# V decay scaling of retention on GpSimd, and K preparation of attention head 0 in pairs

## The chip, the cores and the metric

The kernel runs as one program on 8 cores of one Trainium2 chip. Each core computes 2048 of the 16384 output rows (two sequences of 8192, four cores each) and takes all 8192 columns of its sequence as input. There is no exchange between the cores. The metric is the device time in microseconds of the slowest core.

The engines are TensorE (PE), VectorE (DVE), ScalarE (ACT), GpSimd (POOL) and SyncE (SP). Each runs its own list of instructions in program order, and waits on semaphores for what others make.

## The reference, cut to what matters

An encoder block: RMSNorm and a wide input projection, multi-head latent attention (8 heads, keys of 64 + 32, QK-norm and rotary part) beside bidirectional retention (8 heads, keys of 64, values of 128, chunks of 128), a gated merge, and a SwiGLU FFN. What the change touches:

```python
k = rms_norm(k, g_kn)                      # attention: K of each head, normalised over 96 columns
k = concat([k[..., :64], rope(k[..., 64:], positions)])

def step(state, inp):                      # retention, forward; the backward direction is the same, flipped
    qi, ki, vi = inp
    inner = (qi @ ki.T * decay_in) @ vi
    cross = (qi * q_decay) @ state
    new_state = state * chunk_decay + (ki * k_decay).T @ vi
    return new_state, inner + cross
```

The kernel puts k_decay on V instead of K: a chunk of 128 rows has one factor per row (per partition), for each direction.

## The kernel before

All matmul operands are bf16, sums are fp32 in PSUM. PSUM is used as eight banks of 128x512 fp32. The `Buf` objects carry the dependencies: an operation waits for the last writer of what it reads, and for the last writer and all readers of what it writes. PSUM banks are exclusive, so that readers of one bank follow each other too. Tile pools (`RPool`, `PsPool`) hand out their buffers in rotation.

The stages are, in order: the input projections and the retention state of the rows of other cores (to about 940 us); attention (to about 2550); retention (to about 3170); merge and output projection; FFN.

**Attention.** `prep_head(h)` (L759) is a generator that prepares K and Q of a head. For K it runs over 16 blocks of 512 columns. For one block: a matmul makes K in PSUM (L767); VectorE copies it into the fp32 tile `kn` (L769); GpSimd squares it into `sqk` (L771); two matmuls with a matrix of ones sum the squares, those of the rotary part `KRS` too (L777); ScalarE makes 1/sqrt as Ln and Exp (`rstd`, L298 and L300) in the fp32 tile `rk`; VectorE multiplies, into rows 64 to 127 of `Kh` (L783) and rows 0 to 31 (L787). `kn` and `rk` come from `ftmp3` with three buffers (L746), `sqk` from `htmp3` with three. All matmul outputs of the preparation share one bank (`ps_pr`). For heads 1 to 7 the generator is stepped between the score and value matmuls of the head before, and lies beside them. For head 0 it is run through at once (L826), before any scores. The first scores need all of `Kh`.

**Retention.** A loop over 8 heads. For each: four DMAs of weights on GpSimd's queue (`wq_h`, `wg_h` with one buffer each, `wkv_h` with two); small decay tables, among them `scol`, whose three groups of 16 columns are the scales of V; then the **V stage**, 16 chunks t: eight matmuls of 256 columns make K and V of the chunk side by side in one PSUM bank of six (`ps_g`); VectorE multiplies K by the rotary table into `TTt` (L974); ScalarE writes V three times with a scale per partition, `Vt` (L976), `VFt` (L978, forward decay) and `VBt` (L980, backward decay). Then four blocks of 512 columns, each with the projections wq (L1019), wk (L1024) and gate (L1039), and between them steps of the scan. `issue_u(s)` makes the state updates of a step, from `VFt` of chunk s and `VBt` of chunk 15 - s; so the first step needs the last chunk of the V stage. Two VectorE operations (L1002, L1005) carry the states on, and ScalarE copies them to bf16. Then 16 chunks of the output, with a norm at the end of each block of four. The banks of `ps_g` are handed out in rotation to all of these.

Of the kernel before, what the change touches and what calls it, by code (L numbers as in the profile page):

```python
# [10 lines left out]
ALU = mybir.AluOpType  # L11
# [221 lines left out]
def build_nc(debug=False, stop=None):  # L233
# [38 lines left out]
    with P.stack:  # L272
# [485 lines left out]

        def prep_head(h):  # L759
            Kh = Kh2[h % 2]  # L760
            b_Kh = b_Kh2[h % 2]
            Qh = Qh2[h % 2]
            b_Qh = b_Qh2[h % 2]
            for b in range(NB):
                c0 = b * TB
# [179 lines left out]
        for h in range(8):  # L945
# [4 lines left out]
            for (t, bb, d_) in ((wq, b_wq, wqrd), (wg, b_wg, wgrd)):  # L950
# [10 lines left out]
            dve(lambda e: e.tensor_copy(out=scol[:, 0, :], in_=rstd_tm[:, 0:16]), [b_rtm[i] for i in range(NOB)], [b_scol])  # L961
            dve(lambda e: e.tensor_tensor(out=scol[:, 2, :], in0=rstd_tm[:, 0:16], in1=rstd_tm[:, 0:16], op=ALU.mult),
                [b_rtm[i] for i in range(NOB)], [b_scol])
            dve(lambda e, h=h: e.tensor_scalar(out=scol[:, 1, :], in0=scol[:, 2, :], scalar1=dkf[:, h:h + 1], scalar2=0.125,
                                               op0=ALU.mult, op1=ALU.mult), [b_scol, b_dec], [b_scol])
            dve(lambda e, h=h: e.tensor_scalar(out=scol[:, 2, :], in0=scol[:, 2, :], scalar1=dkb[:, h:h + 1], scalar2=0.125,
                                               op0=ALU.mult, op1=ALU.mult), [b_scol, b_dec], [b_scol])
            ps_g = ps_ret
            for t in range(16):
                b = t // 4  # L970
                cs = slice(t * 128, (t + 1) * 128)
                ps, b_ps = ps_g.get1()
                mm(ps[:, 0:256], [(xg_own[:, k, cs], wkv[:, k, :]) for k in range(8)], [b_wk, b_xgown[b]], b_ps)
                dve(lambda e, ps=ps, t=t: e.tensor_tensor(out=TTt[:, t, :], in0=ps[:, 0:128], in1=trigT[:, t, :], op=ALU.mult),  # L974
                    [b_ps, b_trigT[b]], [b_Vt[t]])
                act(lambda e, ps=ps, t=t: e.activation(out=Vt[:, t, :], in_=ps[:, 128:256], func=AF.Copy, scale=scol[:, 0, t:t + 1]),  # L976
                    [b_ps, b_scol], [b_Vt[t]])
                act(lambda e, ps=ps, t=t: e.activation(out=VFt[:, t, :], in_=ps[:, 128:256], func=AF.Copy, scale=scol[:, 1, t:t + 1]),  # L978
                    [b_ps, b_scol], [b_Vt[t]])
                act(lambda e, ps=ps, t=t: e.activation(out=VBt[:, t, :], in_=ps[:, 128:256], func=AF.Copy, scale=scol[:, 2, t:t + 1]),  # L980
                    [b_ps, b_scol], [b_Vt[t]])

            def scans(h=h):
# [6 lines left out]
                def issue_u(s_):  # L990
                    pu, b_pu = ps_g.get1()
                    tf, tb = s_, 15 - s_
                    mm(pu[:, 0:128], [(TTt[:, tf, :], VFt[:, tf, :])], [b_Vt[tf]], b_pu)
                    mm(pu[:, 128:256], [(TTt[:, tb, :], VBt[:, tb, :])], [b_Vt[tb]], b_pu)
                    pus[s_] = (pu, b_pu)
# [324 lines left out]
```

How the kernel before makes its waits and increments, by code:

```python
        def run_engine(ename, eng):  # L159
            known = {}
            for o in prog.ops[ename]:
                waits = [(d.sem, d.val) for d in o.deps]
                if o.is_dma and o.val > 16:
                    waits.append((o.sem, o.val - 16))
                for (s, v) in waits:
                    key = id(s)
                    if known.get(key, 0) >= v:
                        continue
                    eng.wait_ge(s, v)
                    known[key] = v
                if o.fn is None:
                    continue
                ins = o.fn(eng)
                if o.is_dma:
                    ins.then_inc(o.sem, 16)
                elif o.signal:
                    ins.then_inc(o.sem, 1)
```

## Time and profile before

| | us |
|---|---|
| timed runs | 4391.49, 4125.77 |
| their median | 4258.63 |
| profiled execution | 4131.65 |
| its span, slowest core (1) | 4130.1 |
| spans of the eight cores | 4110.1 to 4130.1 |
| mean granted TensorE clock of the cores | 0.870 to 0.876 |

The profiled execution is described by a page (busy time of each engine, the span in forty slices, the costliest groups of instructions) and a trace that can be asked for groups, for stretches of time and for single instructions. All times in it are counted from the start of the span. In a timeline row, what stands in brackets at the end is the time for which the engine sat idle just before the instruction, and what it waited for. A group's row ends in the same way, summed. Matmul durations are modelled to the end of the pipeline, and overlap with the next; how often a matmul starts is read from their starts.

### The profile page before, as it was taken

The page shows a single profiled execution, that of the slowest core. Times are in us where ns is not written, and L with a number is a line of the kernel's source. Part 1 is how long each engine was busy: PE and PEld are TensorE (multiplying, and loading weights), DVE is VectorE, ACT ScalarE, POOL GpSimd, SP SyncE. Part 2 cuts the span into 40 slices and gives each one's busy share as a digit, 9 for nine tenths or more (in the row PEclk, how much of TensorE's full clock was granted, in tenths as well). Part 3 has the DMA queues.
Part 4 walks back from the last instruction along what each step waited for, and adds up shares of the span by engine and source line. Part 5 has one row for each costly group of instructions (what it writes and reads, how often), then busy time and mean ns, then how long its engine had stood idle before and what let it go on. Part 6 is the DMA issues. An engine that isn't in the chain of part 4 may idle for free.

```text
span 4130.1 us, 53935 instructions; the slowest of 8 cores (4110.1 to 4130.1 us)
## 1 busy us (share of the span) xinstructions
PE 3062.5 (74%) x14528; PEld 1328.4 (32%) x14528; DVE 1598.5 (39%) x2799; ACT 1898.8 (46%) x2882; POOL 321.8 (8%) x348
## 2 busy tenths in 40 slices
PE   1666687882387877878788795777775677759999
PEld 0222233340133333333333232434332233324444
DVE  1444455553333333333333314454553233332233
ACT  2333322211287878778787784656554111110100
POOL 0000000000111111111111100000000111011110
PEclk9788898895599999999899997888987878979999
DMA  4111101100000000000000000010011765376445
GB/s 78 41 41 51 52 26 37 41 14 8 0 1 1 1 1 1 1 1 1 1 1 1 1 1 11 11 21 11 11 21 38 91 87 89 70 131 86 56 40 108
DMA packets 199887, 132.67 MB, mean 32 GB/s; under 512 B 159380, under 2 KB 159636, under 8 KB 198952
## 3 DMA queue, kind: packets, MB, share of 16 engines
q0 software_dynamic: 156656, 53.62, 12.3%
q1 hardware_dynamic: 42936, 75.61, 6.5%
q8 instruction: 125, 2.05, 0.2%
q14 instruction: 170, 1.39, 0.1%
HBM read 166.03 MB, written 16.78 MB: 44 GB/s over the span
## 4 chain that ended last, share of the span: by engine, by line
PE 58%; DVE 13%; ACT 10%; DMA 9%; issue 8%; POOL 2%; DVEq 0%; SPq 0%; ACTq 0%; POOLq 0%
PE psum L292 47%; PE psum L859 10%; DMA xs<-xT 4%; ACT pt L856 3%; DVE ftmp L863 3%; DMA wgt<-wgate 1%; ACT ftmp L298 1%; ACT L298 1%; POOL htmp L797 1%; DVE Vh L823 1%; ACT VFt L978 1%; ACT Vt L976 1%; DMA xs<-x1s 1%; ACT ftmp L300 1%; ACT sq L516 1%
## 5 line engine op out<-in xcount | busy, mean ns | idle before, releaser
L856 ACT ACTIVATE pt<-psum 128x1024 bf16<-128x1024 f32 x1024 | 960.5, 1046 | 247.6 <-PE psum L292 246.3
L859 PE MATMUL psum<-pt,Vh 128*128 128x512 bf16 x2048 | 634.9, 393 | 147.3 <-ACT pt L856 56.2
L292 PE MATMUL psum<-Qh,Kh 128*128 128x512 bf16 x2048 | 638.3, 396 | 0.0
L292 PE MATMUL psum<-x1n,wgu 128*128 128x512 bf16 x1408 | 312.5, 386 | 39.8 <-DMA xs<-x1s 29.5
L859 PEld LDWEIGHTS psum<-pt,Vh 128*128 128x128 bf16 x2048 | 185.5, 99 | 458.2 <-issue 335.4
L783 DVE SCALAR_TENSOR_TENSOR Kh<-ftmp,gkaug,ftmp 64x512 bf16<-64x512 f32 x128 | 96.2, 752 | 497.4 <-ACT ftmp L300 496.9
L292 PEld LDWEIGHTS psum<-Qh,Kh 128*128 128x128 bf16 x2048 | 196.7, 101 | 258.1 <-issue 63.1
L298 ACT ACTIVATE ftmp<-psum,eps_t 128x512 f32<-128x512 f32 x212 | 149.5, 705 | 180.5 <-PE psum L292 179.8
L292 PE MATMUL psum<-wkall,xgb 128*128 128x512 bf16 x768 | 221.7, 435 | 0.0
L1208 ACT ACTIVATE ftmp<-psum 128x512 f32<-128x512 f32 x88 | 52.5, 597 | 367.7 <-PE psum L292 367.7
L771 POOL TENSOR_TENSOR htmp<-ftmp 64x512 bf16<-64x512 f32 x128 | 132.8, 1037 | 970.6 <-PE psum L292 568.7
L292 PEld LDWEIGHTS psum<-x1n,wgu 128*128 128x128 bf16 x1408 | 139.3, 99 | 212.7 <-issue 52.1
L292 PE MATMUL psum<-wvall,xgb 128*128 128x512 bf16 x768 | 192.2, 388 | 0.0
L292 PE MATMUL psum<-sq,ones_bf 128*128 128x512 bf16 x128 | 55.7, 615 | 176.1 <-ACT sq L516 176.1
L863 DVE RECIPROCAL ftmp<-psum 64x512 f32<-64x512 f32 x32 | 107.5, 3360 | 173.7 <-PE psum L859 169.0
L292 PE MATMUL psum<-htmp,ones_bf 64*128 64x512 bf16 (+1 forms) x184 | 82.5, 453 | 101.1 <-POOL htmp L771 75.3
L292 PE MATMUL psum<-wkv_h,xg_own 128*128 128x256 bf16 x1024 | 141.1, 295 | 16.8 <-ACT VBt L980 4.8
L292 PE MATMUL psum<-actT,wdn 128*128 128x512 bf16 x704 | 152.4, 379 | 0.0
L1209 DVE TENSOR_TENSOR actT<-psum,ftmp 128x512 bf16<-128x512 f32 x88 | 60.7, 692 | 236.9 <-PE psum L292 236.9
L300 ACT ACTIVATE ftmp<-ftmp 128x512 f32<-128x512 f32 x212 | 133.4, 629 | 19.7 <-ACT ftmp L298 0.4
L516 ACT ACTIVATE sq<-xs 128x512 bf16<-128x512 f32 x128 | 80.3, 628 | 108.5 <-DMA xs<-xT 103.8
L482 ACT ACT_TABLE_LOAD x29 | 37.2, 1283 | 194.0 <-DVE ftmp L480 194.0
(259 smaller groups left out, 4176.4 us busy)
## 6 DMA issues: line engine op xcount, KB each, us to landing
xs<-xT SPq DMA_DIRECT2D x160, 256.0 KB, 3.0
wgt<-wgate POOLq DMA_DIRECT2D x64, 256.0 KB, 5.0
xs<-x1s SPq DMA_DIRECT2D x64, 256.0 KB, 6.7
wgu<-wgu POOLq DMA_DIRECT2D x44, 256.0 KB, 5.6
x1s<-x1t SPq DMA_DIRECT2D x32, 256.0 KB, 3.1
yT<-ftmp SPq DMA_DIRECT2D x32, 256.0 KB, 3.4
wdn<-wdown POOLq DMA_DIRECT2D x16, 224.0 KB, 6.8
wkall<-wkall POOLq DMA_DIRECT2D x1, 2048.0 KB, 20.5
```

The lines of the kernel that those rows point to most:

```text
L292: P.op("pe", lambda e, l=l, r=r, i=i: e.matmul(out, lhsT=l, rhs=r, start=(i == 0), stop=(i == n - 1)), reads, [wbuf])
L298: act(lambda e: e.activation(out=out, in_=ps_in, func=AF.Ln, scale=1.0 / n, bias=eps_t[0:ps_in.shape[0], eps:eps + 1]), list(reads) + [b_e ...
L300: act(lambda e: e.activation(out=out, in_=out, func=AF.Exp, scale=-0.5), [wbuf], [wbuf])
L516: act(lambda e, xs=xs, sq=sq, k=k: e.activation(out=sq[:, k, :], in_=xs[:], func=AF.Square), [b_xs], [b_sq])
L771: pool(lambda e, sqk=sqk, kn=kn: e.tensor_tensor(out=sqk[64:128, :], in0=kn[64:128, :], in1=kn[64:128, :], op=ALU.mult), [b_kn], [b_sqk])
L783: dve(lambda e, kn=kn, rk=rk, c0=c0, Kh=Kh: e.scalar_tensor_tensor(out=Kh[64:128, c0:c0 + TB], in0=kn[64:128, :], scalar=gkaug[64:128, 0:1 ...
L797: pool(lambda e, sqq=sqq, qa=qa: e.tensor_tensor(out=sqq[:], in0=qa[:], in1=qa[:], op=ALU.mult), [b_qa], [b_sqq])
L856: act(lambda e, pt=pt, sc=sc: e.activation(out=pt[:], in_=sc[:], func=AF.Exp), [b_s0, b_s1], [b_pt])
L859: P.op("pe", lambda e, po=po, kt=kt, pt=pt, i=i: e.matmul(po, lhsT=Vh[:, kt, :], rhs=pt[:, i * 512:(i + 1) * 512], start=(kt == 0), stop=( ...
L863: dve(lambda e, rec=rec, po=po: e.reciprocal(out=rec[0:64, :], in_=po[64:128, :]), [b_po], [b_rec])
L1208: act(lambda e, gt=gt, pg=pg: e.activation(out=gt[:], in_=pg, func=AF.Silu), [b_pg], [b_gt])
L1209: dve(lambda e, gt=gt, pu=pu, ci=ci, c0=c0: e.tensor_tensor(out=actT[:, ci, c0:c0 + TB], in0=pu, in1=gt[:], op=ALU.mult), [b_pu, b_gt], [b ...
```

## The change

Three edits. The first: K of head 0 is prepared by a new function, `prep_k_pairs`, two blocks at a time and with the outputs in the six banks that later hold the scores; Q of head 0 is still prepared by `prep_head`. The second: `VFt` and `VBt` are written by GpSimd from `Vt`, no longer by ScalarE from PSUM, with a `Buf` of their own per chunk. The third follows from it: since `Vt` already holds one factor of `rstd`, the scales in `scol` hold one less, and the operation that squared it is gone.

```diff
+        def prep_k_pairs(h):
+            Kh = Kh2[h % 2]
+            b_Kh = b_Kh2[h % 2]
+            psp = PsPool(pairs[0:3])
+            for b0 in range(0, NB, 2):
+                st = []
+                for b in (b0, b0 + 1):
+                    c0 = b * TB
+                    ps, b_ps = psp.get1()
+                    mm(ps, [(wkvbk[:, h, :], ckvn[:, c0:c0 + TB])], [b_w3, b_ckvn[b]], b_ps)
+                    kn, b_kn = f_pool.get()
+                    dve(... tensor_copy(out=kn[64:128, :], in_=ps[64:128, :]), [b_ps], [b_kn])
+                    sqk, b_sqk = h_pool.get()
+                    pool(... tensor_tensor(out=sqk[64:128, :], in0=kn[64:128, :], in1=kn[64:128, :], op=ALU.mult), [b_kn], [b_sqk])
+                    st.append((b, c0, kn, b_kn, sqk, b_sqk))
+                st2 = []
+                for (b, c0, kn, b_kn, sqk, b_sqk) in st:
+                    ps2, b_ps2 = psp.get1()
+                    mm(ps2, [(ones_bf[64:128, :], sqk[64:128, :]), (ones_bf[32:64, :], KRS[32:64, c0:c0 + TB])],
+                       [b_sqk, b_KRS[b], b_const], b_ps2)
+                    st2.append((b, c0, kn, b_kn, ps2, b_ps2))
+                for (b, c0, kn, b_kn, ps2, b_ps2) in st2:
+                    rk, b_rk = f_pool.get()
+                    rstd(rk[:], ps2, 96.0, 0, [b_ps2], b_rk)
+                    dve(... Kh[64:128, c0:c0 + TB] = kn * gkaug * rk, as L783)
+                    dve(... Kh[0:32, c0:c0 + TB] = KRS * rk, as L787)
-        for _ in prep_head(0):
+        prep_k_pairs(0)
+        for _ in prep_head(0, skip_k=True):
             pass
...
+        b_VF = [Buf("VF%d" % i) for i in range(16)]
+        b_VB = [Buf("VB%d" % i) for i in range(16)]
...
-            dve(... tensor_tensor(out=scol[:, 2, :], in0=rstd_tm[:, 0:16], in1=rstd_tm[:, 0:16], op=ALU.mult), ...)
-            dve(... tensor_scalar(out=scol[:, 1, :], in0=scol[:, 2, :], scalar1=dkf[:, h:h + 1], scalar2=0.125, ...), ...)
-            dve(... tensor_scalar(out=scol[:, 2, :], in0=scol[:, 2, :], scalar1=dkb[:, h:h + 1], scalar2=0.125, ...), ...)
+            dve(... tensor_scalar(out=scol[:, 1, :], in0=rstd_tm[:, 0:16], scalar1=dkf[:, h:h + 1], scalar2=0.125, ...), ...)
+            dve(... tensor_scalar(out=scol[:, 2, :], in0=rstd_tm[:, 0:16], scalar1=dkb[:, h:h + 1], scalar2=0.125, ...), ...)
...
-                act(... activation(out=VFt[:, t, :], in_=ps[:, 128:256], func=AF.Copy, scale=scol[:, 1, t:t + 1]), [b_ps, b_scol], [b_Vt[t]])
-                act(... activation(out=VBt[:, t, :], in_=ps[:, 128:256], func=AF.Copy, scale=scol[:, 2, t:t + 1]), [b_ps, b_scol], [b_Vt[t]])
+                pool(... tensor_scalar(out=VFt[:, t, :], in0=Vt[:, t, :], scalar1=scol[:, 1, t:t + 1], scalar2=None, op0=ALU.mult), [b_Vt[t], b_scol], [b_VF[t]])
+                pool(... tensor_scalar(out=VBt[:, t, :], in0=Vt[:, t, :], scalar1=scol[:, 2, t:t + 1], scalar2=None, op0=ALU.mult), [b_Vt[t], b_scol], [b_VB[t]])
...
-                    mm(pu[:, 0:128], [(TTt[:, tf, :], VFt[:, tf, :])], [b_Vt[tf]], b_pu)
-                    mm(pu[:, 128:256], [(TTt[:, tb, :], VBt[:, tb, :])], [b_Vt[tb]], b_pu)
+                    mm(pu[:, 0:128], [(TTt[:, tf, :], VFt[:, tf, :])], [b_Vt[tf], b_VF[tf]], b_pu)
+                    mm(pu[:, 128:256], [(TTt[:, tb, :], VBt[:, tb, :])], [b_Vt[tb], b_VB[tb]], b_pu)
```

## Rows read from the trace of the kernel before

**Rows 1.** The page: busy time of each engine, TensorE clock in forty slices.

```profile
PE 3062.5 (74%) x14528; PEld 1328.4 (32%) x14528; DVE 1598.5 (39%) x2799; ACT 1898.8 (46%) x2882; POOL 321.8 (8%) x348
...
PEclk9788898895599999999899997888987878979999
```

**Rows 2.** Groups, head-0 K preparation (979 to 1082 us): busy, mean, idle, releaser.

```profile
L771 POOL TENSOR_TENSOR htmp<-ftmp 64x512 bf16<-64x512 f32 x16 | 16.6, 1037 | 102.0 <-DVE ftmp L769 102.0
L783 DVE SCALAR_TENSOR_TENSOR Kh<-ftmp,gkaug,ftmp 64x512 bf16<-64x512 f32 x15 | 11.3, 752 | 65.9 <-ACT ftmp L300 65.9
```

**Rows 3.** Timeline: first, one middle and last K block: start, duration us, engine.

```profile
985.00 0.75 DVE L783 SCALAR_TENSOR_TENSOR Kh<-ftmp,gkaug,ftmp 64x512 bf16<-64x512 f32 x1 [5.45 <-ACT ftmp L300]
...
1052.24 0.69 DVE L769 COPY ftmp<-psum 64x512 f32<-64x512 f32 x1
1053.27 1.04 POOL L771 TENSOR_TENSOR htmp<-ftmp 64x512 bf16<-64x512 f32 x1 [5.56 <-DVE ftmp L769]
...
1054.55 0.58 PE L292 MATMUL psum<-htmp,ones_bf 64*128 64x512 bf16 x1 [3.97 <-POOL htmp L771]
...
1055.77 0.69 ACT L298 ACTIVATE ftmp<-psum,eps_t 128x512 f32<-128x512 f32 x1 [5.19 <-PE psum L292]
...
1056.55 0.63 ACT L300 ACTIVATE ftmp<-ftmp 128x512 f32<-128x512 f32 x1
...
1057.28 0.75 DVE L783 SCALAR_TENSOR_TENSOR Kh<-ftmp,gkaug,ftmp 64x512 bf16<-64x512 f32 x1 [4.34 <-ACT ftmp L300]
...
1058.13 0.68 DVE L787 TENSOR_TENSOR Kh<-KRS,ftmp 32x512 bf16<-32x512 bf16 x1
1058.85 0.69 DVE L769 COPY ftmp<-psum 64x512 f32<-64x512 f32 x1
1083.68 0.75 DVE L783 SCALAR_TENSOR_TENSOR Kh<-ftmp,gkaug,ftmp 64x512 bf16<-64x512 f32 x1 [4.34 <-ACT ftmp L300]
```

**Rows 4.** Windows, V stages of retention heads 2, 3; after POOL: granted clock, DMA.

```profile
2721.34:2740.47 19.13, 17.84 (x129) 13.21 (x128) 7.61 (x26) 14.64 (x40) 0.00 (x0) 0.86 0.00 1
2796.10:2815.07 18.97, 16.90 (x130) 12.27 (x129) 7.54 (x26) 14.76 (x40) 0.00 (x0) 0.94 0.01 2
```

**Rows 5.** Timeline of retention heads 2 and 3, V stage to third block.

```profile
2721.34 13.99 PE L292 MATMUL psum<-wkv_h,xg_own 128*128 128x256 bf16 x96
...
2726.97 0.37 ACT L976 ACTIVATE Vt<-psum,scol 128x128 bf16<-128x128 f32 x1 [1.32 <-DVE TTt L974]
...
2727.75 0.29 DVE L974 TENSOR_TENSOR TTt<-psum,trigT 128x128 bf16<-128x128 f32 x1 [0.48 <-PE psum L292]
...
2732.12 0.29 DVE L974 TENSOR_TENSOR TTt<-psum,trigT 128x128 bf16<-128x128 f32 x1 [0.58 <-PE psum L292]
...
2740.47 1.89 PE L292 MATMUL psum<-xg_own,wq_h 128*128 128x512 bf16 x8
...
2745.86 0.37 ACT L980 ACTIVATE VBt<-psum,scol 128x128 bf16<-128x128 f32 x1
...
2746.37 0.22 PE L292 MATMUL psum<-VBt,TTt 128*128 128x128 bf16 x1 [2.23 <-ACT VBt L980]
...
2750.91 1.89 PE L292 MATMUL psum<-xg_own,wq_h 128*128 128x512 bf16 x8
...
2759.45 1.89 PE L292 MATMUL psum<-xg_own,wq_h 128*128 128x512 bf16 x8
...
2802.76 0.29 DVE L974 TENSOR_TENSOR TTt<-psum,trigT 128x128 bf16<-128x128 f32 x1 [0.33 <-PE psum L292]
...
2815.07 1.89 PE L292 MATMUL psum<-xg_own,wq_h 128*128 128x512 bf16 x8 [0.25 <-ACT VBt L980]
```

**Rows 6.** Groups of POOL instructions over the whole span, shapes apart.

```profile
L797 POOL TENSOR_TENSOR htmp<-ftmp 128x512 bf16<-128x512 f32 x32 | 40.1, 1252 | 250.9 <-PE psum L859 114.7 <-PE psum L292 114.4 <-DVE ftmp L795 21.8
...
L366 POOL IOTA cp<- 128x512 f32 x1 | 0.6, 582 | 0.1
...
L317 POOL IOTA cf<- 128x128 f32 x1 | 0.2, 243 | 0.4 <-POOLq L234 0.4
```

More of the change, by code:

```diff
@@ L757, in build_nc, with prep_head @@
         po_bank = (pairs[3][0][:, 0:512], pairs[3][1])
-        def prep_head(h):
+        def prep_k_pairs(h):
[9 more added lines that the diff above has]
+                    kn, b_kn = f_pool.get()
+                    dve(lambda e, kn=kn, ps=ps: e.tensor_copy(out=kn[64:128, :], in_=ps[64:128, :]), [b_ps], [b_kn])
+                    sqk, b_sqk = h_pool.get()
+                    pool(lambda e, sqk=sqk, kn=kn: e.tensor_tensor(out=sqk[64:128, :], in0=kn[64:128, :], in1=kn[64:128, :], op=ALU.mult),
+                         [b_kn], [b_sqk])
+                    st.append((b, c0, kn, b_kn, sqk, b_sqk))
[8 more added lines that the diff above has]
+                    rstd(rk[:], ps2, 96.0, 0, [b_ps2], b_rk)
+                    dve(lambda e, kn=kn, rk=rk, c0=c0, Kh=Kh: e.scalar_tensor_tensor(out=Kh[64:128, c0:c0 + TB], in0=kn[64:128, :],
+                                                                                     scalar=gkaug[64:128, 0:1], in1=rk[64:128, :],
+                                                                                     op0=ALU.mult, op1=ALU.mult),
+                        [b_kn, b_rk, b_const], [b_Kh])
+                    dve(lambda e, rk=rk, c0=c0, Kh=Kh, b=b: e.tensor_tensor(out=Kh[0:32, c0:c0 + TB], in0=KRS[0:32, c0:c0 + TB], in1=rk[0:32, :],
+                                                                            op=ALU.mult), [b_KRS[b], b_rk], [b_Kh])
+        def prep_head(h, skip_k=False):
             Kh = Kh2[h % 2]
@@ L763, in prep_head @@
             b_Qh = b_Qh2[h % 2]
-            for b in range(NB):
+            for b in range(0 if skip_k else NB):
                 c0 = b * TB
@@ L961, in build_nc @@
             dve(lambda e: e.tensor_copy(out=scol[:, 0, :], in_=rstd_tm[:, 0:16]), [b_rtm[i] for i in range(NOB)], [b_scol])
[L962 to L967, printed above, removed]
+            dve(lambda e, h=h: e.tensor_scalar(out=scol[:, 1, :], in0=rstd_tm[:, 0:16], scalar1=dkf[:, h:h + 1], scalar2=0.125,
+                                               op0=ALU.mult, op1=ALU.mult), [b_rtm[i] for i in range(NOB)] + [b_dec], [b_scol])
+            dve(lambda e, h=h: e.tensor_scalar(out=scol[:, 2, :], in0=rstd_tm[:, 0:16], scalar1=dkb[:, h:h + 1], scalar2=0.125,
+                                               op0=ALU.mult, op1=ALU.mult), [b_rtm[i] for i in range(NOB)] + [b_dec], [b_scol])
             ps_g = ps_ret
@@ L977, in build_nc @@
                     [b_ps, b_scol], [b_Vt[t]])
[L978 to L981, printed above, removed]
+                pool(lambda e, t=t: e.tensor_scalar(out=VFt[:, t, :], in0=Vt[:, t, :], scalar1=scol[:, 1, t:t + 1], scalar2=None, op0=ALU.mult),
+                     [b_Vt[t], b_scol], [b_VF[t]])
+                pool(lambda e, t=t: e.tensor_scalar(out=VBt[:, t, :], in0=Vt[:, t, :], scalar1=scol[:, 2, t:t + 1], scalar2=None, op0=ALU.mult),
+                     [b_Vt[t], b_scol], [b_VB[t]])
             def scans(h=h):
```

## The prediction

> **What bounds the kernel now.** I read the page first. TensorE is busy for 74% of the span and ScalarE for 46%, POOL for 8% [rows 1], so no engine is the bound everywhere, and each edit has to be priced in its own stage. There are two: the preparation of K for attention head 0 (about 979 to 1084 us) and the eight retention heads (about 2574 us on, some 75 us each).
>
> For the first I read the groups of that window. POOL is busy 16.6 us and sat idle 102 us before its squares; VectorE sat idle 65.9 us before the Kh multiply [rows 2]. Nobody is full: it is a chain of latencies. The timeline gives its links. For one block, from start to start: copy to square 1.03, square to the sum of squares on TensorE 1.28, that to Ln 1.22, Ln to Exp 0.78, Exp to L783 0.73, L783 to L787 0.85, L787 to the next copy 0.72, in all 6.61 us [rows 3]. From the first L783 (985.00) to the last (1083.68) are 15 periods, 6.58 us each; 16 blocks take 105.3 us.
>
> For retention I read the timeline of heads 2 and 3. In the V stage TensorE makes 16 tiles into six PSUM banks, and ScalarE empties each with three activations. In head 2 TensorE starts at 2721.34 and ScalarE only at 2726.97. While TensorE sets the pace, L974 comes every 0.874 us (2727.75 to 2732.12, five periods). ScalarE ends with VBt 15 at 2746.23: (2746.23 - 2726.97)/16 = 1.20 us per tile. So TensorE first runs ahead, then waits for banks, and is through with V at 2740.47. It does wq and wk, and then stands 2.23 us until VBt 15 is there, which the first scan step needs [rows 5]. Here ScalarE's third activation ends last, and both waits lie on TensorE's path.
>
> **Part 1, K prep in pairs.** The instructions stay the same, 16 times each; only the order and the banks change. I lay the links of [rows 3] out for two blocks, time 0 at the first copy. Copy 0 at 0, copy 1 at 0.72. Square 0 at 1.03, square 1 when POOL is free, 2.10. Sums at 2.31 and 3.38. Ln 0 at 3.53, Exp 0 at 4.31, L783 at 5.04 to 5.79, L787 at 5.89. Ln 1 could start at 4.98, behind Exp 0. But ftmp3 has three buffers: kn 0, kn 1 and rk 0 take all of them, and rk 1 gets that of kn 0, which L783 of block 0 reads until 5.79. So Ln 1 starts at about 5.84, Exp 1 at 6.62, L783 at 7.35, L787 at 8.20, and the next copy at 8.92, since VectorE runs in program order. Eight pairs take 71.4 us: **33.9 us saved**. Bounds: without the buffer wait the next copy would come at about 8.2 (VectorE's own chain sets it), 40 us saved; if each link of block 1 came 1 us later than laid out, 26 us. TensorE stands idle through this stretch and the first scores need all of Kh, so the gain moves the end. The Q preparation behind it is unchanged.
>
> **Part 2, V decay on POOL.** ScalarE loses 2 of 3 activations per tile, 256 in all, about 0.37 us each [rows 5]. A bank is now released by Vt; at some 0.46 us per tile ScalarE is no bound. V becomes bound by TensorE. In head 2 the tile before the L974 of 2727.75 is the fourth; twelve more at 0.874 put the last L974 at 2738.24, and TensorE is free 0.2 earlier, at 2738.04 instead of 2740.47: 2.4 us. In head 3 the L974 of 2802.76 is the sixth tile; ten more at 0.874 give 2811.5, less 0.2 is 2811.3, instead of 2815.07: 3.8 us. The difference is how early the clock rose: granted 0.86 against 0.94 in the two V stages [rows 4]. I take 3.0 for each of eight heads, nearer the lower: 24 us.
>
> Next the wait for VBt 15. With it, from wq of block 0 to wq of block 1 are 10.44 us; a block without it takes 8.54 (2750.91 to 2759.45) [rows 5]. The difference of 1.9, less 0.1 because block 0 has one scan issue more, is 1.8 us, eight times: 14.4 us. It is less than the 2.23 waited, since VectorE caught up in the meantime.
>
> The new POOL work is 32 operations per head, 128x128 bf16 in and out with one scale per partition. No row shows it. From below: an IOTA of 128x128, which reads nothing, takes 0.243 us. From above by like size: the two-input square takes 1.252 us for 128x512; the IOTA rows (0.582 for 512 columns) leave 0.13 fixed, so (1.252 - 0.13)/4 + 0.13 = 0.41 us for 128 columns. The outer bound is 1.252 itself [rows 6]. One input lies between reading none and reading two, so I take 0.33, 0.37 with the gap. POOL begins about 6.2 us after TensorE's V start in head 2; 32 x 0.37 = 11.8 is less than the 15.8 over which the tiles arrive, so POOL follows the tiles and is done about 18.4 after V start. TensorE wants VBt 15 behind wq and wk, each 1.89 us to the end of its pipeline and overlapping a little, say 3.5 together, at 16.7 + 3.5 = 20.2. The work is hidden and costs nothing, up to (20.2 - 6.2)/32 = 0.44 us per operation; beyond, each 0.1 costs 3.2 us per head. Nothing else is queued on POOL in that time: the next head's four weight DMAs stand behind these 32 operations, but the first of them waits for the last wq matmul anyway, long after.
>
> The Trainium skill, in GPSIMD Engine Reference, sections 3.1 and 4.1, speaks against the change: ordinary elementwise work does not belong on GpSimd, at about 2.6 cycles an element with two inputs, though one input runs near line rate. An estimate by that figure is 128 x 2.6 / 1.2 GHz = 0.28 us plus dispatch, so by the page too the sum would stay as it is; the square at 128x512 agrees (1.11 us by the page and dispatch, 1.252 in the row). It tells that POOL is slower than VectorE, not that it is slower than the slack here.
>
> The small edit to scol takes one VectorE operation of 16 columns out of a head's start. It hides behind tiles already made, at no gain that I count.
>
> **Sum.** 33.9 + 24 + 14.4 = 72.3 us. The profiled execution took 4131.65 us (span 4130.1): 4059.3, or 1.75% less. Of the two timed runs one is next to that execution (4125.77), the other (4391.49) far above; their median of 4258.63 lies between them and describes neither, and I forecast on the profile's own terms.
>
> **Rivals.**
> (A) POOL becomes the bound. At 1.252 + 0.04 per operation it ends 6.2 + 41.3 = 47.5 us after V start instead of 24.9, 22.6 us later per head: 181 us lost, 34 gained, about 4279. It undoes the retention gain at (24.9 - 6.2)/32 = 0.58 and makes the whole 2% slower when a head loses 14.6 us, at 1.04 us per operation. For it: no row of this form. Against it: four times as many columns and two inputs cost only 1.252.
> (B) K alone gains. VectorE and ScalarE chains of the Q, K and gate blocks take back what V gives, or POOL lands at about 0.58: 4131.65 - 33.9 = 4098. Against it: blocks 1 to 3 run at 8.54 without any V behind them.
> (C) Both gain, and the clock comes up earlier. With all 16 tiles at 0.874 a V stage takes 14.0 instead of about 16.0: another 16 us, 4043, over 2%. For it: a shorter, denser stretch, and TensorE no longer stands before the scan. Against it: what precedes each V stage, where the clock is lost, is unchanged.
> (D) It does not do what it says: pairs run no faster than single blocks and POOL ends with ScalarE's old time, 4132.
>
> **How the numbers follow.** Forecast 0.64, (A) 0.04, (B) 0.15, (C) 0.12, (D) 0.05. Two per cent, about what a measurement of this kernel can tell from no change, is 82.6 us, or 4049. The forecast's own range: 26 to 40 for K, 2.4 to 3.8 eight times for V, 14 for the scan, that is 59 to 85 us, 4047 to 4073; a sliver of it passes 4049. The range reaches down past (C) to 4032 and up past (B) to 4106, and leaves out (A) and (D). Faster: (C) and 0.08 of the forecast, 0.20. Slower: (A), mostly, 0.04. The rest is within 2%, 0.76.
>
> **What would show it.** In the profile after: L783 of the head-0 pairs twice in about 8.9 us, a wait of ScalarE's second Ln for L783; POOL operations of 0.25 to 0.41 us; wq of block 0 about 16 us after V start and wq of block 1 8.5 us later; no wait of TensorE before the first scan. It would be wrong if POOL took over 0.44 us, or if TensorE waited for a POOL product.

## The result, and the profile after

The change makes the kernel faster by 0.3%: the ratio to the kernel before is 0.9968, with a 95% interval of 0.9957 to 0.998. The forecast was 1.75% faster (4059 us), and its range ended at 4106. The profiled execution of the changed kernel took 4112.15 us against 4131.65: 19.5 us less, where 72.3 were forecast. (Executions in which one die, that is four of the eight cores, ran at a lower clock are left out of all ratios here, and so the medians of 4134.19 before and 4123.6 after are not compared.)

The page of the changed kernel, the counterpart of [rows 1]:

```profile
PE 3048.9 (74%) x14528; PEld 1332.7 (32%) x14528; DVE 1595.1 (39%) x2791; ACT 1813.7 (44%) x2626; POOL 470.2 (11%) x604
```

85 us of work left ScalarE and 148 came to POOL. Where the time went is read from two groups of instructions that mark the ends of stages: ScalarE's work on the scores (attention), and the first gate of the merge stage. First the kernel before, then the changed one; the numbers behind the count are the shortest, median and longest duration in ns, then the starts of the first and the last:

```profile
L856 ACT ACTIVATE pt<-psum x1024: 1005/1026/1387, 1123.2 to 2512.2; 128x1024 bf16<-128x1024 f32 x171
L1142 DVE TENSOR_TENSOR ftmp<-psum,rstdx_own x64: 691/692/693, 3221.8 to 3573.2; 128x512 f32<-128x512 f32 x64
```

```profile
L889 ACT ACTIVATE pt<-psum x1024: 1005/1026/1392, 1091.5 to 2482.3; 128x1024 bf16<-128x1024 f32 x171
L1175 DVE TENSOR_TENSOR ftmp<-psum,rstdx_own x64: 691/692/693, 3205.8 to 3556.7; 128x512 f32<-128x512 f32 x64
```

The scores start 31.7 us earlier and end 29.9 us earlier. The first gate of the merge stage starts only 16.0 us earlier. So attention kept what K preparation gained, and retention, which was to add 38, took 14 away.

The start of the scores by itself compares two executions badly, since the K preparation does not begin at the same time in each: VectorE's first copy of head 0 starts at 978.85 in the kernel before, at 993.27 in `e2_v_on_pool_only`, which is the same up to there, and at 974.46 to 994.18 in the kernels with the pairs. From that copy to the first score the same code takes the same time within 0.1 us:

| kernel | K of head 0 | first copy | first score | between, us |
|---|---|---|---|---|
| before | single blocks | 978.85 | 1123.2 | 144.4 |
| `e2_v_on_pool_only` | single blocks | 993.27 | 1137.6 | 144.3 |
| changed kernel | pairs | 979.58 | 1091.5 | 111.9 |
| `e1_k_pairs_only` | pairs | 983.88 | 1095.9 | 112.0 |
| `e7_pairs_own_rk` | pairs, second rk of its own | 994.18 | 1098.8 | 104.6 |
| `e6_k_skew` | skewed, square on POOL | 987.69 | 1075.6 | 87.9 |
| `e10_skew_split` | skewed, square on POOL | 988.39 | 1076.3 | 87.9 |
| `e9_skew_actsq_split` | skewed, square on ScalarE | 989.56 | 1068.8 | 79.2 |

The pairs take 32.5 us out of this stretch.

**K preparation.** One pair of blocks in the changed kernel, the counterpart of [rows 3] (L784 is L783 of before, L788 is L787, L770 is L769):

```profile
994.53 0.75 DVE L784 SCALAR_TENSOR_TENSOR Kh<-ftmp,gkaug,ftmp 64x512 bf16<-64x512 f32 x1 [3.55 <-ACT ftmp L300]
995.39 0.68 DVE L788 TENSOR_TENSOR Kh<-KRS,ftmp 32x512 bf16<-32x512 bf16 x1
995.43 0.69 ACT L298 ACTIVATE ftmp<-psum,eps_t 128x512 f32<-128x512 f32 x1 [1.00 <-DVE Kh L784]
...
997.01 0.75 DVE L784 SCALAR_TENSOR_TENSOR Kh<-ftmp,gkaug,ftmp 64x512 bf16<-64x512 f32 x1 [0.94 <-ACT ftmp L300]
...
1003.61 0.75 DVE L784 SCALAR_TENSOR_TENSOR Kh<-ftmp,gkaug,ftmp 64x512 bf16<-64x512 f32 x1 [3.73 <-ACT ftmp L300]
```

From 994.53 to 1003.61 are 9.08 us, where 8.92 were laid out. The second Ln (995.43) waits for L784 of the first block, whose buffer it is to write, as the lay-out had it.

**Retention.** The groups of POOL, the counterpart of [rows 6]:

```profile
L1011 POOL TENSOR_SCALAR VFt<-Vt,scol 128x128 bf16<-128x128 bf16 x128 | 75.8, 592 | 197.2 <-ACT Vt L1009 197.2
L1013 POOL TENSOR_SCALAR VBt<-Vt,scol 128x128 bf16<-128x128 bf16 x128 | 75.8, 592 | 0.0
```

An operation takes 0.592 us, where 0.33 was taken and 0.41 was the upper bound by like size. Head 2 in time, the counterpart of [rows 5]:

```profile
2702.34 8.89 PE L292 MATMUL psum<-wkv_h,xg_own 128*128 128x256 bf16 x80 [1.31 <-ACT Vt L1009]
2702.49 0.59 POOL L1011 TENSOR_SCALAR VFt<-Vt,scol 128x128 bf16<-128x128 bf16 x1 [21.03 <-ACT Vt L1009]
...
2711.07 1.89 PE L292 MATMUL psum<-xg_own,wq_h 128*128 128x512 bf16 x8
...
2720.44 0.59 POOL L1013 TENSOR_SCALAR VBt<-Vt,scol 128x128 bf16<-128x128 bf16 x1
...
2721.18 0.27 PE L292 MATMUL psum<-VBt,TTt 128*128 128x128 bf16 x1 [6.43 <-POOL VBt L1013]
...
2725.94 0.38 PE L292 MATMUL psum<-xg_own,wq_h 128*128 128x512 bf16 x1
```

POOL runs without a gap from 2702.49 to 2721.03: 32 operations, 0.579 us each from start to start. TensorE has wq and wk behind it and waits 6.43 us for the last VBt, where it waited 2.23 for ScalarE's.

The wait costs more than its own length. The eight gate matmuls behind it, at the start of head 1 in the changed kernel, behind the wait of 2.23 us in head 2 of the kernel before, and in head 1 of `e3_vf_pool_vb_act` (below), where TensorE has no such wait:

```profile
2645.19 3.62 PE L292 MATMUL psum<-xg_own,wg_h 128*128 128x512 bf16 x8
```

```profile
2747.07 3.45 PE L292 MATMUL psum<-xg_own,wg_h 128*128 128x512 bf16 x8
```

```profile
2635.19 1.89 PE L292 MATMUL psum<-xg_own,wg_h 128*128 128x512 bf16 x8
```

The granted clock of TensorE was 0.50 from 2643.85 to 2648.80 in the first, 0.54 from 2747.50 to 2750.90 in the second and 1.00 over the whole block in the third. After the long waits TensorE ran at the lower of its two levels or close to it, and its gate matmuls took nearly twice as long. So part of what a block 0 with a wait takes longer is clock, in the kernel before as well.

The waits of TensorE summed over the retention stage (engine and line, for whom, us, times, longest), changed kernel:

```profile
PE psum L292 <- POOL VBt L1013: 51.4, 8, 6.4
PE psum L292 <- ACT Vt L1009: 7.0, 7, 1.7
```

The second row was not in the forecast at all. A bank was to be free as soon as TensorE wanted it. It is late because VectorE begins the stage late. Here is the start of head 1:

```profile
2621.12 0.29 DVE L993 TENSOR_TENSOR Dh<-dtmp 128x128 f32<-128x128 f32 x1
2623.36 0.17 DVE L996 COPY scol<-rstd_tm 128x16 f32<-128x16 f32 x1 [1.95 <-issue]
```

VectorE stands 1.95 us, waiting for nothing that the profile shows. In the kernel before L958 and L961, the same two operations, are 0.21 us apart, with no gap. The gap stands in heads 1 to 7, 14.0 us in all, and not in head 0.

### The profile page after: what moved, and what is told of

It is laid out like the page before. It is cut to its first block, busy times and chain, and to the rows that moved or that the text cites. A ratio compares the mean times of both kernels' runs of the same rounds, so it can differ in the third digit from the quotient of the medians.

```text
span 4110.6 us, 54265 instructions; the slowest of 8 cores (4096.6 to 4110.6 us)
## 1 busy us (share of the span) xinstructions
PE 3048.9 (74%) x14528; PEld 1332.7 (32%) x14528; DVE 1595.1 (39%) x2791; ACT 1813.7 (44%) x2626; POOL 470.2 (11%) x604
## 4 chain that ended last, share of the span: by engine, by line
PE 59%; DVE 12%; DMA 9%; ACT 9%; issue 7%; POOL 3%; DVEq 1%; SPq 0%; ACTq 0%; POOLq 0%
PE psum L292 48%; PE psum L892 10%; DMA xs<-xT 4%; ACT pt L889 3%; DVE ftmp L896 3%; ACT ftmp L298 1%; DMA wgt<-wgate 1%; DMA xs<-x1s 1%; POOL htmp L829 1%; DVE Vh L855 1%; ACT L298 1%; ACT ftmp L300 1%; POOL VBt L1013 1%; ACT sq L516 1%; DVE vf L691 1%
## 5 line engine op out<-in xcount | busy, mean ns | idle before, releaser
L292 PE MATMUL psum<-x1n,wgu 128*128 128x512 bf16 x1408 | 309.8, 383 | 39.8 <-DMA xs<-x1s 26.6
L815 DVE SCALAR_TENSOR_TENSOR Kh<-ftmp,gkaug,ftmp 64x512 bf16<-64x512 f32 x112 | 84.2, 751 | 426.1 <-ACT ftmp L300 425.7
L803 POOL TENSOR_TENSOR htmp<-ftmp 64x512 bf16<-64x512 f32 x112 | 116.2, 1037 | 871.4 <-PE psum L292 570.1
L292 PE MATMUL psum<-wkv_h,xg_own 128*128 128x256 bf16 x1024 | 129.7, 293 | 10.7 <-ACT Vt L1009 7.0
```

The lines of the kernel that those rows point to most:

```text
L292: P.op("pe", lambda e, l=l, r=r, i=i: e.matmul(out, lhsT=l, rhs=r, start=(i == 0), stop=(i == n - 1)), reads, [wbuf])
L803: pool(lambda e, sqk=sqk, kn=kn: e.tensor_tensor(out=sqk[64:128, :], in0=kn[64:128, :], in1=kn[64:128, :], op=ALU.mult), [b_kn], [b_sqk])
L815: dve(lambda e, kn=kn, rk=rk, c0=c0, Kh=Kh: e.scalar_tensor_tensor(out=Kh[64:128, c0:c0 + TB], in0=kn[64:128, :], scalar=gkaug[64:128, 0:1 ...
```

## The experiments

Two theories of the result. **Theory 1**: the POOL operations are dearer than the slack of 0.44 us, end last before the scan, and eat the K gain. **Theory 2**: POOL is innocent; what K preparation gains is given back later, or the extra POOL work disturbs the other engines.

### Each part alone

`e1_k_pairs_only` is the kernel before with `prep_k_pairs(0)`; `e2_v_on_pool_only` is the changed kernel without it:

```diff
-        prep_k_pairs(0)
-        for _ in prep_head(0, skip_k=True):
+        for _ in prep_head(0):
```

> Kernel before with the K pairs of head 0 alone; V decay stays on ScalarE. Theory 1 (POOL's V scaling, 0.58 us an operation, ends last before the scan and eats the K gain): this edit keeps its whole gain, 32 us as the start of the scores shows in the changed kernel (1123.2 to 1091.5 us), about 4100, ratio 0.992. Theory 2 (the K gain is given back later in attention, and POOL is innocent): ratio 0.997 as in the whole change. Pair period 9.1 us either way.

> V decay on POOL alone, K of head 0 as before. Theory 1: 32 operations of 0.58 us per head end about 2 us later than ScalarE did; eight heads lose 14 to 20 us, ratio 1.003 to 1.005, and TensorE waits some 6.4 us for the last VBt in each head. Theory 2: no loss, ratio 1.000.

K pairs alone: ratio 0.993 (0.9906 to 0.9954), 29 us by the ratio, and 112.0 us from the first copy to the first score, as in the whole change. V decay on POOL alone: 1.004 (1.0023 to 1.0057), 16 us slower, with the same 51.4 us of waits for VBt:

```profile
PE psum L292 <- POOL VBt L1012: 51.4, 8, 6.4
```

The two parts add up to the whole (0.993 x 1.004 = 0.997). Theory 2's first form falls: the K gain reaches the end when it is alone.

### Half the POOL work

`e3_vf_pool_vb_act`, the changed kernel with:

```diff
-                pool(lambda e, t=t: e.tensor_scalar(out=VBt[:, t, :], in0=Vt[:, t, :], scalar1=scol[:, 2, t:t + 1], scalar2=None, op0=ALU.mult),
+                act(lambda e, t=t: e.activation(out=VBt[:, t, :], in_=Vt[:, t, :], func=AF.Copy, scale=scol[:, 2, t:t + 1]),
```

> The whole change, but VBt is scaled by ScalarE from Vt, so POOL has 16 operations per head instead of 32. Theory 1: VFt follows the tiles (0.58 under 0.87 us), ScalarE takes 2 x 0.46 per tile and ends about 20.8 us after V start, TensorE waits under 1 us instead of 6.4; wq of block 0 to wq of block 1 falls from 14.7 to about 9 us, about 45 us less than the whole change, near 4075, ratio to before 0.985 to 0.988. Rival (POOL work as such disturbs TensorE or VectorE, or the block chains take the gain back): no better than 4100, ratio 0.992 or more.

Ratio 0.9825 (0.9802 to 0.9848), better than expected. In head 1 wq of block 0 and of block 1:

```profile
2630.30 1.89 PE L292 MATMUL psum<-xg_own,wq_h 128*128 128x512 bf16 x8
...
2638.85 1.89 PE L292 MATMUL psum<-xg_own,wq_h 128*128 128x512 bf16 x8
```

8.55 us apart, a plain block's time (8.54 in [rows 5]), and no wait for VFt or VBt is left among the long ones. From wq of head 0 (2560.43) to that of head 1 a head takes 69.9 us; before it took 74.6 (heads 2 to 3, [rows 5]). The forecast of 4.8 us a head was right for a kernel whose decay scaling keeps up. As the three gate rows above show, part of it is the clock that TensorE no longer loses.

### The price of the operation

`e4_price`, the changed kernel with operations on scratch tiles in retention head 7, three of each form:

```diff
+            if h == 7:
+                for rep_ in range(3):
+                    for (w, src, dst) in ((32, pbf, pbo), (64, pbf, pbo), (128, pbf, pbo), (128, pff, pbo)):
+                        pool(... tensor_scalar(out=dst[:, 0:w], in0=src[:, 0:w], scalar1=scol[:, 1, 0:1], scalar2=None, op0=ALU.mult) ...)
+                    for w in (64, 128):
+                        pool(... tensor_scalar with scalar1=0.5 ...); pool(... tensor_tensor(in0=pbf, in1=pbf) ...); pool(... tensor_copy ...)
+                    for w in (32, 64):
+                        dve(... tensor_scalar with scalar1=scol[:, 1, 0:1] ...)
```

> The whole change, plus POOL and VectorE operations on scratch tiles in retention head 7, three of each form, to read their prices: POOL tensor_scalar with a per-partition scale at 32, 64, 128 columns, with an immediate at 64 and 128, tensor_tensor and copy at 64 and 128, VectorE tensor_scalar at 32 and 64. Theory a (a fixed cost per instruction of this form, with a small slope): 128 columns 0.59, 64 columns 0.50 or more. Theory b (a cost per element of about 3.5 ns): 64 columns 0.35, 32 columns 0.24. If the per-partition scale is what is dear, the immediate form is near 0.3 us at 128.

Groups of POOL and VectorE on the scratch tiles, busy us and mean ns:

```profile
L1055 POOL TENSOR_SCALAR pbo<-pbf,scol 128x128 bf16<-128x128 bf16 x3 | 1.8, 602 | 0.5 <-POOL pbo L1055 0.5
L1055 POOL TENSOR_SCALAR pbo<-pff,scol 128x128 bf16<-128x128 f32 x3 | 1.8, 602 | 0.5 <-POOL pbo L1055 0.5
L1057 POOL TENSOR_SCALAR pbo<-pbf 128x128 bf16<-128x128 bf16 x3 | 1.6, 529 | 0.5 <-POOL pbo L1057 0.5
L1055 POOL TENSOR_SCALAR pbo<-pbf,scol 128x64 bf16<-128x64 bf16 x3 | 1.3, 443 | 0.5 <-POOL pbo L1055 0.5
L1059 POOL TENSOR_TENSOR pbo<-pbf 128x128 bf16<-128x128 bf16 x3 | 1.2, 399 | 0.4
L1055 POOL TENSOR_SCALAR pbo<-pbf,scol 128x32 bf16<-128x32 bf16 x3 | 1.1, 359 | 1.7 <-DVE pbo L1063 1.7
L1061 POOL COPY pbo<-pbf 128x128 bf16<-128x128 bf16 x3 | 0.9, 293 | 0.4
```

Neither theory a nor b holds alone. From 64 to 128 columns tensor_scalar grows by 0.159 us, 2.5 ns a column, on some 0.28 us that do not depend on the width. The immediate instead of the per-partition scale saves only 0.073, an fp32 input costs nothing more. The two-input tensor_tensor takes 0.399 us, which is near the 0.41 of the upper bound. So the scaling of the bound was sound; the assumption that one input costs less than two was not.

### All of it on POOL, in the cheap form

`e8_pool_tt`, the changed kernel with the same 32 operations a head on the same engine, for VFt and VBt alike:

```diff
-                pool(lambda e, t=t: e.tensor_scalar(out=VFt[:, t, :], in0=Vt[:, t, :], scalar1=scol[:, 1, t:t + 1], scalar2=None, op0=ALU.mult),
+                pool(lambda e, t=t: e.tensor_tensor(out=VFt[:, t, :], in0=Vt[:, t, :], in1=scol[:, 1, t:t + 1].broadcast_to([128, 128]), op=ALU.mult),
```

> The whole change, all 32 decay operations of a head on POOL, but written as tensor_tensor of Vt with the scale broadcast along the columns. The earlier look priced POOL tensor_tensor at 0.399 us for 128 columns against 0.602 for tensor_scalar. Theory 1 (POOL's end sets the scan, nothing is lost up to 0.44 us an operation): 0.40 each, POOL ends about 19 us after V start, TensorE's wait for VBt goes from 6.4 us a head to under 0.5, time near 4063, ratio 0.983 as with VBt on ScalarE. Rival (the broadcast operand is as dear as the scale, or the number of POOL operations is what costs): ratio stays at 0.995 to 0.998.

```profile
L1011 POOL TENSOR_TENSOR VFt<-Vt,scol 128x128 bf16<-128x128 bf16 x128 | 49.8, 389 | 196.7 <-ACT Vt L1009 147.0 <-DVE TTt L1007 49.6
```

0.389 us each, and the ratio is 0.9833 (0.9809 to 0.9856): 1.3% against the changed kernel for the form in which one operation is written. In this run no wait of TensorE for POOL stands among the long ones. Number and place of the operations are unchanged, so neither is what cost. POOL's busy time fell too, but where the time was lost is named by the waits: 51.4 us for VBt in the changed kernel, none here. Theory 2's second form falls with it.

### On VectorE

`e5_v_decay_dve` makes both on VectorE, one chunk behind L1007:

```diff
+            def vdec(t):
+                dve(... tensor_scalar(out=VFt[:, t, :], in0=Vt[:, t, :], scalar1=scol[:, 1, t:t + 1], ...) ...)
+                dve(... tensor_scalar(out=VBt[:, t, :], in0=Vt[:, t, :], scalar1=scol[:, 2, t:t + 1], ...) ...)
...
-                pool(... VFt ...)
-                pool(... VBt ...)
+                if t >= 1:
+                    vdec(t - 1)
```

> The whole change, with both decay operations on VectorE from Vt, one chunk behind the rotary multiply of K. Price from the earlier look 0.24 us at 64 columns, so 0.25 to 0.30 at 128; VectorE per chunk 0.29 + 2 x 0.28 = 0.85 us, near TensorE's 0.87. If only the engine's price counts: as fast as VBt on ScalarE, near 4065, ratio 0.984. Rival: VectorE starts 6 tiles late in each head and cannot catch up at 0.85 a tile, so it ends about 20 to 21 us after V start and TensorE waits up to 2 us a head: ratio 0.985 to 0.989.

Ratio 0.9836 (0.9796 to 0.9875), 0.249 us an operation. Three ways of keeping up with the tiles (POOL and ScalarE, POOL with tensor_tensor, VectorE) give the same time within their intervals. Here VectorE is not what ends last either: the sum 0.29 + 2 x 0.25 is under 0.87.

### The buffer wait in the K pairs

`e7_pairs_own_rk` gives the second rk of a pair a buffer of its own, `kx`, in the space of a `pt` tile that is not in use before the scores:

```diff
-                    rk, b_rk = f_pool.get()
+                    rk, b_rk = f_pool.get() if b == b0 else (kx, pt_pool.items[0][1])
```

> The whole change, with the second rk of each pair in a buffer of its own (lent by a pt tile), so that the second Ln no longer waits for L784 of the first block. If that wait costs what the lay-out says, the pair period falls from 9.1 to about 8.3 us, VectorE's own chain then setting it, and K takes 6 us less. If it costs nothing, 9.1 stays.

```profile
1008.29 0.75 DVE L786 SCALAR_TENSOR_TENSOR Kh<-ftmp,gkaug,ftmp 64x512 bf16<-64x512 f32 x1 [3.55 <-ACT ftmp L300]
...
1009.93 0.75 DVE L786 SCALAR_TENSOR_TENSOR Kh<-ftmp,gkaug,kx 64x512 bf16<-64x512 f32 x1
...
1016.53 0.75 DVE L786 SCALAR_TENSOR_TENSOR Kh<-ftmp,gkaug,ftmp 64x512 bf16<-64x512 f32 x1 [3.74 <-ACT ftmp L300]
```

The pair takes 8.24 us, and the second L786 waits for nothing but VectorE. The wait was worth 0.84 us in this pair, where the lay-out had 0.72. From the first copy to the first score are 104.6 us instead of 111.9, so K preparation is shorter by 7.3 us, of 6 expected. Its one execution took 4110.76 us against 4112.15, which cannot tell 7 us from none.

### A skewed pipeline instead of pairs

`e6_k_skew` has the copy and square of block b+2 ahead of the norm of block b, with six fp32 buffers, three of them in the space of `pt`:

```diff
+            for b in range(2):
+                stage_a(b)                     # matmul, copy, square
+            for b in range(NB):
+                if b + 2 < NB:
+                    stage_a(b + 2)
+                stage_c(b)                     # sums of squares, Ln, Exp, the two multiplies
```

> The whole change, with the 16 K blocks of head 0 in a skewed pipeline instead of pairs (copy and square of block b+2 ahead of the norm of block b; six fp32 buffers, three of them lent by the pt tiles). If VectorE's own work is all that is left, a block takes 2.3 us: 16 blocks 40 us instead of 72, ratio 0.989 to 0.990 to before. If another chain (ScalarE, POOL, the two-buffer rk) binds, 2.8 to 3.5 us a block and a gain of 16 to 27 us over the whole change.

Ratio 0.9895 (0.9851 to 0.9938), and from the first copy to the first score are 87.9 us, 24.0 fewer than in the changed kernel (the start of the scores alone, 1075.6 against 1091.5, would give 15.9, because this execution began its K preparation 8.1 us later). A block takes 2.95 us, not 2.3, and the timeline shows why:

```profile
1001.93 0.75 DVE L788 SCALAR_TENSOR_TENSOR Kh<-kx,gkaug,kx 64x512 bf16<-64x512 f32 x1
...
1002.22 1.36 POOL L777 TENSOR_TENSOR htmp<-ftmp 64x512 bf16<-64x512 f32 x1 [1.59 <-PE psum L292]
1002.78 1.34 DVE L792 TENSOR_TENSOR Kh<-KRS,kx 32x512 bf16<-32x512 bf16 x1
```

The multiply L792 takes 1.34 us where it took 0.68 in [rows 3], the square 1.36 where it took 1.04. The square begins while L788 runs and lasts until 1003.58, 0.90 us after L788 is done; L792 begins while the square runs and lasts until 1004.12, 0.54 after the square. The square and L792 each look held for most of the time until the other engine's operation is through; L788, which began before the square, keeps its 0.75.

`e10_skew_split` joins this with VBt on ScalarE, and `e9_skew_actsq_split` also moves the square to ScalarE, reading PSUM, one block ahead of the Ln:

```diff
-                pool(... tensor_tensor(out=sqk[64:128, :], in0=kn[64:128, :], in1=kn[64:128, :], op=ALU.mult), [b_kn], [b_sqk])
+                act(lambda e, sqk=sqk, ps=ps: e.activation(out=sqk[64:128, :], in_=ps[64:128, :], func=AF.Square), [b_ps], [b_sqk])
```

> The skewed K pipeline with the square on POOL, and VBt on ScalarE. The two gains should add: 16 to 18 us over pairs, and the split's 0.9825: ratio 0.978 to 0.980. Block period 2.95 us, the multiply of KRS at 1.34 us as before.

> K of head 0 in the skewed pipeline with the square made by ScalarE from PSUM, one block ahead of the Ln, so that POOL has no part in it; VBt scaled by ScalarE as in the run with the split. In the skewed run with POOL the multiply of KRS took 1.34 us instead of 0.68 and the square 1.36 instead of 1.04, 2.95 us a block. If that is VectorE and POOL in each other's way (both operations read SBUF), the multiply is back at 0.68 and a block takes 2.3 to 2.5 us, K ends 7 to 10 us earlier than in the skewed run. If the multiply is slow for another reason (its place behind the copy, the buffers lent by pt), it stays at 1.34. Whole kernel: 4131 less 61 for K and 38 for retention, near 4035, ratio 0.976.

Without POOL, the same stretch of `e9_skew_actsq_split` (L791 and L795 are the two multiplies):

```profile
1002.26 0.75 DVE L791 SCALAR_TENSOR_TENSOR Kh<-kx,gkaug,kx 64x512 bf16<-64x512 f32 x1
...
1003.12 0.68 DVE L795 TENSOR_TENSOR Kh<-KRS,kx 32x512 bf16<-32x512 bf16 x1
...
1003.83 0.69 DVE L775 COPY ftmp<-psum 64x512 f32<-64x512 f32 x1
...
1004.55 0.75 DVE L791 SCALAR_TENSOR_TENSOR Kh<-ftmp,gkaug,kx 64x512 bf16<-64x512 f32 x1
```

The multiply is back at 0.68 us, a block takes 2.29, and from the first copy to the first score are 79.2 us, 8.7 fewer than in the joined kernel with the square on POOL (87.9). Ln and Exp come one block earlier too, but the buffers and the order of VectorE's queue are the same in both, and what changed is how long the multiply itself takes, so the two engines were in each other's way. The Trainium skill, in SBUF — State Buffer, section "Who interferes with whom", says that a VectorE instruction with two SBUF inputs contends with a GpSimd instruction that reads SBUF; both multiplies are of that kind, and the trace agrees with its 1.34 and 0.68 us. The copy from PSUM is not of that kind. In these two kernels it never runs beside a square; in the changed kernel the second copy of a pair (two from 998.58, busy for 1.30 us) is still running when the square of 999.60 begins, and neither is longer than elsewhere.

Whole kernels: 0.9787 (0.9759 to 0.9814) with the square on POOL, 0.9784 (0.9745 to 0.9823) on ScalarE. With `e12_best_one_wait` below they are the fastest of this study, 2.1 to 2.2% under the kernel before, and not told apart by time; the 8.7 us of difference are seen in the trace alone.

### The gap ahead of scol

`e11_one_wait_scol` is the changed kernel in which an operation that writes scol waits only for the last reader on each engine:

```diff
+        if any(b.name == "scol" for b in writes):
+            last = {}
+            for d in deps:
+                if not d.is_dma:
+                    last[d.eng] = max(last.get(d.eng, -1), self.pos[id(d)])
+            deps = [d for d in deps if d.is_dma or self.pos[id(d)] == last[d.eng]]
```

> The whole change, with one edit in the bookkeeping: an operation that writes scol waits only for the last reader on each engine, not for each of the 32 POOL readers of the head before by itself. In the changed kernel VectorE stands 1.95 us without work ahead of L996 in each head (0.84 us where POOL has only 16 readers), and everything behind it, L1007, Vt and POOL's start, is late by as much. Theory (32 semaphore waits of 0.06 us in VectorE's queue, a cost of the change that was not in the sum): the 1.95 us go, POOL ends 1.9 us earlier per head, 15 us in all, ratio 0.993. Rival (the gap is something else, such as the wait for TensorE or a slow first access): the gap stays and the ratio is 0.997.

Ratio 0.9922 (0.9899 to 0.9946). VectorE's rows at the start of head 1, and TensorE's wait for POOL in it:

```profile
2617.24 0.29 DVE L1001 TENSOR_TENSOR Dh<-dtmp 128x128 f32<-128x128 f32 x1
2617.45 0.17 DVE L1004 COPY scol<-rstd_tm 128x16 f32<-128x16 f32 x1
```

```profile
2637.94 0.22 PE L300 MATMUL psum<-VBt,TTt 128*128 128x128 bf16 x1 [4.70 <-POOL VBt L1021]
```

The gap is gone, and in head 1 TensorE waits 4.70 us instead of 6.43; over the eight heads the waits for VBt fall from 51.4 to 40.8 us, those for Vt from 7.0 to 1.9. From the start of V to wq of block 1, heads 1 to 7 take 29.6 us on average, where the changed kernel takes 31.8 and the kernel before 29.5: 2.2 us a head, 15 in seven heads, as expected. By the ratios (0.9968 to 0.9922) it is 19 us, which agrees within both intervals. 1.95 us for 32 waits is 0.061 us each; `e3_vf_pool_vb_act`, with 16 POOL readers of scol, shows a gap of 0.84, or 0.053 each.

`e12_best_one_wait` does the same for every operation of the fastest kernel:

> The skewed K pipeline with the square on ScalarE and VBt on ScalarE, with one wait per engine for every operation of the kernel. VectorE's gap of 0.84 us ahead of scol goes in each head; it lies beside TensorE's first six tiles, so that at most 3 to 7 us come of it. Elsewhere runs of waits may have cost time that this view does not name. Ratio 0.975 to 0.978; if waits cost nothing anywhere on the path, 0.978 as without the edit.

Ratio 0.9776 (0.9753 to 0.98): not told apart from 0.9784. Where POOL does not end last, the waits lie beside TensorE's work.

## Why the prediction was wrong, step by step

**What bounds the two stages: right.** Both chains were read as they are. Edits that shortened what ended last moved the time, or the stage in the trace where the time could not tell, and the stages between kept it.

**K in pairs, 33.9 us: right.** A pair took 9.08 us for 8.92, the stretch from the first copy to the first score became 32.5 us shorter, and alone the edit gave 29 us. The term for the three buffers was right too: 0.84 us a pair in `e7_pairs_own_rk`, 0.72 laid out.

**V made by TensorE's pace, 24 us: right in size, in part by luck.** In the changed kernel head 1's V stage takes 16.63 us, from 2617.12 to wq at 2633.75, for the 16.7 of the forecast. Its row in the windows of that kernel (length, busy time by engine, granted clock):

```profile
2617.12:2633.75 16.63, 16.40 (x130) 13.55 (x129) 7.20 (x24) 8.27 (x21) 8.58 (x15) 0.86 0.01 2
```

Heads 1 to 7 take 16.6 to 17.3 us (18.9 to 19.1 before), which gives 2.2 us a head, and head 0 gives 4.6: 20 us in all. But what set it was not only TensorE's pace. In heads 1 to 4 TensorE goes on with the seventh tile 7.9 us after V start, when `Vt` has freed a bank, and the ten tiles left take 8.7 at 0.87 each, so that the stage is 16.62 or 16.63 in each of them. Where VectorE is not late (`e11_one_wait_scol`) it takes 15.1 to 16.7.

**Rival (C), an earlier clock: not seen.** No V stage of the changed kernel came near 14.0 us. Without the wait for VBt (`e3_vf_pool_vb_act`) heads 1 to 7 take 15.6 to 16.7, at a granted clock of 0.83 to 0.93.

**The wait before the scan, 14.4 us: the size was right, the reason only in part.** Without it, block 0 takes 8.55 us instead of 10.44 in `e3_vf_pool_vb_act`. The text put the difference between 2.23 and 1.9 down to VectorE. What it did not see is that the gate matmuls behind the wait were slow (3.45 us against 1.89), so that the wait costs clock too.

**The price of a POOL operation: this step failed.** It was bracketed by 0.243 and 0.41 us, and 0.33 was taken, because "one input lies between reading none and reading two". The measured price is 0.592 (0.579 a step), above the upper bound by like size and well under the outer bound of 1.252. The bound itself came from a tensor_tensor and was right for a tensor_tensor (0.389 to 0.399). It was no bound for another operation. That the range missed follows from here: the range for the time took the inner bracket as the whole doubt; the outer row stood in the text with a chance of 4%, though nothing in the trace excluded any price between 0.41 and 1.25. The Trainium skill, in GPSIMD Engine Reference, section 4.1, has one input at about line rate, and the estimate of 0.28 us that the text drew from section 3.1 lay near the value taken; with the 0.14 by which the text's own row of the square exceeds that figure (1.252 against 1.11) it would have been 0.42, an estimate too, for two inputs, and tensor_tensor measured 0.399. For tensor_scalar the measurement differs: 2.5 ns a column, against 1.7 for the two-input tensor_tensor ((0.399 - 0.292)/64, the 0.292 from `e4_price` at 64 columns); the copy, which has one input too, takes 0.9 ((0.293 - 0.236)/64, from the same run).

**The thresholds: borne out as far as tested.** The text had nothing lost up to 0.44 us an operation, and the retention gain gone at 0.58. At 0.39 (`e8_pool_tt`) the kernel has the gain. At 0.58 with VectorE on time (`e11_one_wait_scol`) a head takes 29.6 us from V start to wq of block 1, and 29.5 before: no gain and no loss. No run has a price between the two, so the 0.44 itself is not shown.

**When POOL begins: a second step failed.** The sum had POOL start 6.2 us after V start. In head 1 it started at 2625.17, 8.1 us after. "At no gain that I count" looked at the operation that scol loses and not at the waits that it gets. Every POOL operation reads scol, VectorE writes scol for the next head, and the bookkeeping has it wait for each reader by itself. ScalarE's readers had cost nothing, since VectorE has by then waited for a later ScalarE operation (L991 reads what L990 wrote), and older values of that semaphore are skipped. For POOL no such later wait existed. POOL ends 8.1 + 18.5 = 26.6 us after V start, where ScalarE ended at 24.9: 1.7 us a head. From V start to wq of block 1 head 1 takes 31.9 us, for 29.6 in head 2 of before, so 2.3 us are lost; the other 0.6 lie behind the wait, where the granted clock was 0.50 from the first matmul on (2643.85 to 2649.03 are 5.18 us, for 4.54 in the kernel before, 2746.37 to 2750.91).

**The forecast as a whole.** It named the right rival, (B), with "POOL lands at about 0.58", but as one of two mechanisms at 15%, and priced it at 4098, without the late start. With that start in the seven heads that have it, the same working gives 4131.65 - 33.9 + 7 x 1.7 = 4110; the profiled execution took 4112.15. That it comes so near is partly luck, since the clock is not in it and head 0 is counted as even. The forecast of 4059 itself was reached by `e3_vf_pool_vb_act` (4059.12 in its profiled execution) and nearly by `e8_pool_tt`, kernels in which the decay operations fit into the slack.

## What to carry to other kernels

A price bound from a row of another operation is no bound: when an edit brings an instruction form that the trace does not hold, and the sum has a threshold not far above the guess (here 0.44 against 0.33), the chance belongs to the far side of the threshold until a row of that very form is there. When work moves to an engine for the first time, look at who must later wait for it: each reader on an engine not otherwise waited for is one more semaphore wait in the writer's queue. And once a stage is held by what ends last, ask for the cheapest form that keeps up; here three different forms gave the same time. Measure a stage from its own first instruction: the start of the scores alone would have put the gain of the skewed pipeline at 15.9 us instead of 24.0.

## What the runs showed of the hardware

- POOL, 128 partitions, bf16: tensor_scalar with a per-partition scale 0.359, 0.443 and 0.602 us for 32, 64 and 128 columns, with an immediate 0.529 for 128; tensor_tensor 0.399, copy 0.293 for 128. A multiply by a broadcast column as tensor_tensor is a third cheaper (0.389) than the same as tensor_scalar (0.592).
- A semaphore wait that is already met cost VectorE 0.061 us in its queue (32 in 1.95 us), and shows in the profile as idle time put down to issue.
- TensorE's matmuls after a wait ran at a lower clock: eight of 512 columns took 3.62 us at a granted 0.50 behind a wait of 6.43 us, 3.45 at 0.54 behind 2.23, and 1.89 at 1.00 where there was no such wait.
- The same code took the same time within 0.1 us from the first copy of K to the first score in every execution (111.9 or 112.0 for the pairs as in the changed kernel, six executions), while its start lay between 974.46 and 988.72.
- A VectorE multiply of two SBUF tensors took 1.34 us instead of 0.68 beside a POOL square, and the square 1.36 instead of 1.04; with the square on ScalarE it was 0.68 again.
